# Spreading the write-back of cast weights over four uses in a hybrid decoder block on eight cores

### What is the reference?

```python
def swiglu(x, w1, w3, w2):
    return (jax.nn.silu(x @ w1) * (x @ w3)) @ w2

# x (8, 4096, 1024) float32; D_FF 2816; w_in 1024 x 2560; w_out 1024 x 1024
h = h + 0.5 * swiglu(rmsnorm(h, ffn1_norm), ffn1_w1, ffn1_w3, ffn1_w2)
u = rmsnorm(h, mix_norm)
u_pool, q, k, v, g = split(u @ w_in)
a = pool_mixer(u_pool, pool_w, pool_scale)   # trailing means over 2, 4, 8, 16 positions, a linear map per group
b = retention(q, k, v, g, ret_norm)          # rotary q and k, 4 heads of 128, chunks of 128, decaying state
h = h + concatenate([a, b]) @ w_out
h = h + 0.5 * swiglu(rmsnorm(h, ffn2_norm), ffn2_w1, ffn2_w3, ffn2_w2)
return rmsnorm(h, final_norm)
```

### Which lines change?

Block k is now written to the scratch tensor at its use number k mod 4 (counted from 0) in place of its first use. Up to and including that use it is cast anew from the float32 weights; after it, it is read from the scratch tensor. The writes are issued four stream positions later than the block's own place (LAG). At the start GpSimd casts only four blocks, then waits for x and the first gain vector before it casts the other seven of the ring; the other constants and gain vectors are loaded from ScalarE's queue between gate/up blocks of the first tile, and the rope table and x rows of tile 1 at stream position 30. From tile 1 on, the x rows of the next tile are issued between the loads of projection blocks (in, k = 4, 6, 8) instead of all four right behind the load of the first a1 block. GpSimd casts the a1 blocks that come after the projections in two portions inside its rotary work.

```diff
--- before.py
+++ after.py
@@ -22,6 +22,7 @@
 EPS = 1e-6
 NSTREAM = 80
 NS = 11
+LAG = 4
 
 
 def build_nc(ntiles=S // T):
@@ -229,16 +230,23 @@
         enqueue("b2", last)
         place = {key: n for n, key in enumerate(stream)}
         blk_no = [stage_base[st] + k for st, _, k in stream]
-        first_use = {}
-        for n, k in enumerate(blk_no):
-            first_use.setdefault(k, n)
-
-        cast_slots = [n % NS for n in first_use.values()]
+
+
+        use_no = [blk_no[:n].count(k) for n, k in enumerate(blk_no)]
+        stored_at = {k: min(k % 4, NT - 1) for k in range(NSTREAM)}
+        store_n = {k: n for n, k in enumerate(blk_no) if use_no[n] == stored_at[k]}
+        cast_list = [n for n, k in enumerate(blk_no) if use_no[n] <= stored_at[k]]
+        cast_set = set(cast_list)
+        store_set = set(store_n.values())
 
         def is_cast(n):
-            return first_use[blk_no[n]] == n
+            return n in cast_set
+
+        def is_stored(n):
+            return n in store_set
 
         n_cast = [sum(is_cast(m) for m in range(n % NS, n + 1, NS)) for n in range(len(stream))]
+        n_store = [sum(is_stored(m) for m in range(n % NS, n + 1, NS)) for n in range(len(stream))]
         n_load = [n // NS + 1 - n_cast[n] for n in range(len(stream))]
 
         def slot_read(n):
@@ -254,8 +262,8 @@
         def free_slot(e, n):
             if n >= NS:
                 e.wait_ge(*slot_read(n - NS))
-                if is_cast(n - NS):
-                    e.wait_ge(wb_sem[n % NS], 16 * n_cast[n - NS])
+                if is_stored(n - NS):
+                    e.wait_ge(wb_sem[n % NS], 16 * n_store[n - NS])
 
         def cos_sin(rp, c):
             cos4 = rp[:, c, 0:64].unsqueeze(1).unsqueeze(1).broadcast_to([128, H, 2, 64])
@@ -809,16 +817,27 @@
                 if r == 12:
                     take_pool(ti, 3)
 
-            for i in range(1, 4):
-                e.dma_start(out=gain_t[i][:], in_=gains[i].partition_broadcast(128)).then_inc(g_sem[i], 16)
+            e.dma_start(out=gain_t[0][:], in_=gains[0].partition_broadcast(128)).then_inc(g_sem[0], 16)
             e.wait_ge(s_eps, 1)
             for tt in range(NTT):
                 norm1(0, tt)
             evict_T(xnT, 0, 0, 0)
             evict_T(xnT, 0, 2, 0)
-            e.wait_ge(c_sem, 80)
             for f in range(NF):
                 silu(0, 0, f)
+                if f == 1:
+                    e.dma_start(out=gain_t[1][:], in_=gains[1].partition_broadcast(128)).then_inc(g_sem[1], 16)
+                if f == 4:
+                    e.dma_start(out=mask_t[:], in_=c_mask).then_inc(c_sem, 16)
+                    e.dma_start(out=fac_t[:], in_=c_fac).then_inc(c_sem, 16)
+                    e.dma_start(out=gc_t[:], in_=c_gc).then_inc(c_sem, 16)
+                    e.dma_start(out=pscale_t[:], in_=pscale).then_inc(c_sem, 16)
+                    e.dma_start(out=retg_b[:], in_=retg.partition_broadcast(128)).then_inc(c_sem, 16)
+                if f == 10:
+                    e.dma_start(out=gain_t[2][:], in_=gains[2].partition_broadcast(128)).then_inc(g_sem[2], 16)
+                if f == 16:
+                    e.dma_start(out=gain_t[3][:], in_=gains[3].partition_broadcast(128)).then_inc(g_sem[3], 16)
+            e.wait_ge(c_sem, 80)
             norm_mix(0, 0)
             norm_mix(0, 1)
             evict_T(xmT, nm_idx(0), 0, 0)
@@ -1057,13 +1076,13 @@
                 norm1(0, tt)
             evict_T(xnT, 0, 1, 0)
             evict_T(xnT, 0, 3, 0)
+            for f in range(NF):
+                act(0, 0, f)
             e.wait_ge(c_sem, 80)
             for hh in range(H):
                 r = e.tensor_scalar(out=retg_b[:, hh * 128:(hh + 1) * 128], in0=retg_b[:, hh * 128:(hh + 1) * 128],
                                     scalar1=fac_t[:, hh:hh + 1], scalar2=None, op0=ALU.mult)
             r.then_inc(s_rg, 1)
-            for f in range(NF):
-                act(0, 0, f)
             for i in range(1, 4):
                 e.wait_ge(g_sem[i], 16)
             for tt in range(NTT):
@@ -1137,12 +1156,11 @@
                 final_norm(ti, 3)
 
         def gpsimd_program(e):
-            cast_list = sorted(first_use.values())
             done = [0]
 
 
             def cast_upto(n):
-                while done[0] < NSTREAM and cast_list[done[0]] < n:
+                while done[0] < len(cast_list) and cast_list[done[0]] < n:
                     m = cast_list[done[0]]
                     done[0] += 1
                     free_slot(e, m)
@@ -1185,6 +1203,10 @@
                     e.dma_start(out=y[r0:r0 + 128, :], in_=hbuf[ti % 2][:, tt, :]).then_inc(o_sem[ti % 2][tt], 16)
 
             e.dma_start(out=ident[:], in_=c_ident).then_inc(id_sem, 16)
+            cast_upto(4)
+            e.wait_ge(g_sem[0], 16)
+            for tt in range(NTT):
+                e.wait_ge(x_sem[0][tt], 16)
             cast_upto(NS)
             e.dma_start(out=bands[:], in_=c_bands).then_inc(pw_sem, 16)
             e.dma_start(out=poolw_t[:], in_=pool_w.rearrange("g c e -> c g e")).then_inc(pw_sem, 16)
@@ -1194,6 +1216,9 @@
                 cast_upto(place[("in", i, 0)] + NS)
                 for c in range(NTT):
                     rope_q(i, c)
+                    if c == 2:
+                        cast_upto(place[("in", i, 4)] + NS)
+                cast_upto(place[("in", i, 6)] + NS)
                 if i == 0:
                     e.wait_ge(s_rg, 1)
                 for c in range(NTT):
@@ -1225,35 +1250,38 @@
 
             for tt in range(NTT):
                 load_x(0, tt)
-            e.dma_start(out=gain_t[0][:], in_=gains[0].partition_broadcast(128)).then_inc(g_sem[0], 16)
-            e.dma_start(out=mask_t[:], in_=c_mask).then_inc(c_sem, 16)
-            e.dma_start(out=fac_t[:], in_=c_fac).then_inc(c_sem, 16)
-            e.dma_start(out=gc_t[:], in_=c_gc).then_inc(c_sem, 16)
-            e.dma_start(out=pscale_t[:], in_=pscale).then_inc(c_sem, 16)
-            e.dma_start(out=retg_b[:], in_=retg.partition_broadcast(128)).then_inc(c_sem, 16)
-            load_rope(0)
             for n in range(len(stream)):
                 s = n % NS
                 st, ti, k = stream[n]
-                if is_cast(n):
-                    e.wait_ge(cast_sem[s], 16 * n_cast[n])
-                    e.dma_start(out=scr[blk_no[n]], in_=ring[s][:]).then_inc(wb_sem[s], 16)
-                else:
+                m = n - LAG
+                if m >= 0 and is_stored(m):
+                    e.wait_ge(cast_sem[m % NS], 16 * n_cast[m])
+                    e.dma_start(out=scr[blk_no[m]], in_=ring[m % NS][:]).then_inc(wb_sem[m % NS], 16)
+                if not is_cast(n):
                     free_slot(e, n)
-                    m = first_use[blk_no[n]]
-                    e.wait_ge(wb_sem[m % NS], 16 * n_cast[m])
+                    m = store_n[blk_no[n]]
+                    e.wait_ge(wb_sem[m % NS], 16 * n_store[m])
                     e.dma_start(out=ring[s][:], in_=scr[blk_no[n]]).then_inc(ring_sem[s], 16)
-                if n == 10:
+                if n == 30:
+                    load_rope(0)
                     for tt in range(NTT):
                         load_x(1, tt)
                 if (st, k) == ("b1", 0) and ti >= 1:
                     load_rope(ti)
-                m = n - NS + 1
-                if m >= 0 and stream[m][0] == "in" and stream[m][2] == 0 and 1 <= stream[m][1] < last:
-                    for tt in range(NTT):
-                        load_x(stream[m][1] + 1, tt)
+                if st == "in" and 1 <= ti < last:
+                    if k == 4:
+                        load_x(ti + 1, 0)
+                        load_x(ti + 1, 1)
+                    if k == 6:
+                        load_x(ti + 1, 2)
+                    if k == 8:
+                        load_x(ti + 1, 3)
+            for n in range(len(stream) - LAG, len(stream)):
+                if is_stored(n):
+                    e.wait_ge(cast_sem[n % NS], 16 * n_cast[n])
+                    e.dma_start(out=scr[blk_no[n]], in_=ring[n % NS][:]).then_inc(wb_sem[n % NS], 16)
             for s in range(NS):
-                e.wait_ge(wb_sem[s], 16 * sum(1 for m in cast_slots if m == s))
+                e.wait_ge(wb_sem[s], 16 * sum(1 for m in store_set if m % NS == s))
             for b in range(2):
                 for tt in range(NTT):
                     e.wait_ge(o_sem[b][tt], 16 * ((NT + 1 - b) // 2))
```

### Where does the old version spend its time?

How to read it: one execution, slowest core, us unless ns; L and a number is a source line. 1 busy time by engine, 2 the same in 40 slices (tenths; PEclk the granted TensorE clock), 3 DMA queues, 4 the chain that set the end, 5 groups by cost and what they waited for, 6 DMA issues and landing times.

```text
span 2535.7 us, 36283 instructions; the slowest of 8 cores (2514.1 to 2535.7 us)
## 1 busy us (share of the span) xinstructions
PE 2371.7 (94%) x12188; PEld 1119.8 (44%) x12188; DVE 807.0 (32%) x1301; ACT 793.3 (31%) x1521; POOL 248.4 (10%) x313
## 2 busy tenths in 40 slices
PE   3958999689999899999999989999999999999997
PEld 1424444235444454444444444444544444444443
DVE  1105232034331523215232342324332152352322
ACT  2104522016221452214522153312622145235211
POOL 1014001021000300003000120003000030030000
PEclk9979999899999999999999999999999999999999
DMA  9999559994443643536435454445344364344361
GB/s 204 231 221 235 156 144 219 220 258 147 154 148 127 208 141 114 184 131 213 141 109 191 146 182 143 156 149 194 133 138 161 114 224 142 137 150 142 123 212 64
DMA packets 119409, 418.76 MB, mean 165 GB/s; under 512 B 13760, under 2 KB 17984, under 8 KB 119232
## 3 DMA queue, kind: packets, MB, share of 16 engines
q1 hardware_dynamic: 101856, 355.58, 41.3%
q0 software_dynamic: 16944, 59.28, 12.6%
q10 hardware_dynamic: 432, 1.57, 0.2%
HBM read 400.17 MB, written 58.72 MB: 181 GB/s over the span
## 4 chain that ended last, share of the span: by engine, by line
PE 78%; DMA 15%; issue 2%; ACT 2%; DVE 1%; SPq 1%; POOL 0%; DVEq 0%; ACTq 0%; POOLq 0%
PE ps L305 42%; PE ps L316 22%; DMA ring<-wf 8%; PE ps L328 5%; PE ps L535 4%; DMA scr<-ring 4%; DMA h<-x 3%; PE ps L287 2%; ACT xnb L641 1%; SPq L1245 1%; SPq L1240 1%; ACT v_tok L695 1%; PE ps L440 0%; DVE R L960 0%; PE ps L421 0%
## 5 line engine op out<-in xcount | busy, mean ns | idle before, releaser
L305 PE MATMUL ps<-xnT,ring 128*128 128x512 bf16 x5632 | 1247.3, 380 | 20.0 <-DMA ring<-wf 14.4
L305 PEld LDWEIGHTS ps<-xnT,ring 128*128 128x128 bf16 x5632 | 547.2, 98 | 668.2 <-issue 34.5
L316 PE MATMUL ps<-ring,actT 128*128 128x512 bf16 x2816 | 633.6, 386 | 45.3 <-DMA ring<-wf 45.3
L914 DVE TENSOR_TENSOR actT<-silu,ps 128x512 bf16<-128x512 f32 x352 | 241.5, 686 | 1000.3 <-PE ps L305 876.4
L316 PEld LDWEIGHTS ps<-ring,actT 128*128 128x128 bf16 x2816 | 276.9, 99 | 384.7 <-issue 70.0
L681 ACT ACTIVATE silu<-ps 128x512 f32<-128x512 f32 x352 | 210.3, 598 | 692.3 <-PE ps L305 684.7
L328 PE MATMUL ps<-ring,xmT 128*128 128x512 bf16 x1280 | 301.7, 389 | 0.2 <-issue 0.2
L920 DVE SCALAR_TENSOR_TENSOR h<-ps,h 128x512 f32<-128x512 f32 x128 | 88.4, 691 | 499.8 <-PE ps L316 499.8
L641 ACT ACTIVATE xnb<-h 128x1024 bf16<-128x1024 f32 x96 | 101.8, 1060 | 369.3 <-DVE h L920 129.8
L328 PEld LDWEIGHTS ps<-ring,xmT 128*128 128x128 bf16 x1280 | 125.1, 100 | 139.8 <-issue 13.4
L1185 POOL DMA_DIRECT2D y<-h x32 | 17.4, 545 | 1599.1 <-DVE h L900 1599.1
(11 more groups left out here) (73 smaller groups left out, 1152.8 us busy)
## 6 DMA issues: line engine op xcount, KB each, us to landing
ring<-scr SPq DMA_DIRECT2D x560, 512.0 KB, 4.0
ring<-wf POOLq DMA_DIRECT2D x80, 512.0 KB, 24.3
scr<-ring SPq DMA_DIRECT2D x80, 512.0 KB, 11.7
h<-x SPq DMA_DIRECT2D x32, 512.0 KB, 13.4
y<-h POOLq DMA_DIRECT2D x32, 512.0 KB, 3.7
rope<-c_rope SPq DMA_DIRECT2D x8, 256.0 KB, 4.3
gain<-gains ACTq DMA_DIRECT2D x3, 512.0 KB, 11.1
gain<-gains SPq DMA_DIRECT2D x1, 512.0 KB, 25.5
```

The costliest lines, as they stand in the source:

```text
L305: r = e.matmul(out=psum[2 * (f % 2) + half][:], lhsT=w[:, half, kc, :], rhs=xnT[:, kc, :], start=(kc == 0), stop=(kc == KC - 1))
L316: r = e.matmul(out=psum[4 + tt][:], lhsT=actT[:, f, tt * 128:(tt + 1) * 128], rhs=w[:, m % 4, :], start=(f == 0), stop=(f == NF - 1))
L914: e.tensor_tensor(out=actT[:, f, :], in0=silu_t[f % 2][:], in1=psum[2 * (f % 2) + 1][:], op=ALU.mult).then_inc(s_act, 1)
```

### How long did it take before?

| | |
|---|---|
| time, median of 3 | 2543.08 us (2541.84 to 2543.27) |
| the profiled execution's own time | 2537.25 us |
| its span, slowest core (core 5) | 2535.7 us |
| spans of all cores | 2514.1 to 2535.7 us |
| TensorE (PE) busy | 2371.7 us, 94% |
| VectorE (DVE) busy | 807.0 us, 32% |
| ScalarE (ACT) busy | 793.3 us, 31% |
| GpSimd (POOL) busy | 248.4 us, 10% |
| HBM read / written | 400.17 MB / 58.72 MB |

### Faster or slower?

Faster: a run takes 2.5% less time than it did.

The kernel took 2478.86 us (median) against 2543.18 us for the kernel before: ratio 0.9745, 95% interval 0.9726 to 0.9764. That is 64 us less. In some executions of every kernel the cores of one die show a lower granted clock (0.81 in place of 0.98 at worst) and take longer, as in one of the four of the kernel after, at 2917.44 us; ratios and the readings of traces leave such dies out, and the other three executions took 2476.5 to 2479.43 us.

The account below looks back on a forecast made before the run. The prediction took transfers, not TensorE, to bound both stretches of first uses. It summed 2543 - 80 (fewer stores there) + 11 (waits from recasting) - 5 (spaced x rows) = 2469 us, range 2435 to 2508.

Parts of the forecast that it names:

- Main cause: First uses, a1(0), b1(0) (212 us) and a2(0), b2(0) (168 us): bound by transfers, not by TensorE.
- Price per block: Taken from a2(0), b2(0): 3.5 us per cast block, 1.5 us per 512 KB store, 5.0 us per first use with store.
- way to a slower kernel: Casting queue can't use what stores leave free, 25 and 51 recast blocks 1.5 us late: about 2600 us, chance slower 0.07.
- Second stretch: a2(0) and b2(0): 33 first uses, each 1.1 us cheaper, save 36 us; still bound by transfers at 3.9 us per block.
- First stretch: a1(0) and b1(0): loses about 29 stores of 1.5 us, 44 us.
- TensorE's earlier start: Start of the kernel: worth little while the transfers set the pace; no separate size given.
- Casting again: 25 loads in a1(1), wo(0), b1(1) and about 51 in the first full tile become casts: 11 us of new waits.
- average share: DMA share rises to about 0.93 in a1(1), wo(0), b1(1) and 0.91 in the first full tile; room on average.
- GpSimd issues the casts between its rotary work: With a ring of only 11 blocks, the reason given for putting 11 us of new waits on recasting.
- Spaced x rows: Spacing them relieves ScalarE, behind which TensorE waits 31.3 us; counted as 5 us less.
- two stretches of first uses: a1(0), b1(0) and a2(0), b2(0) together: 80 us less, from 44 and 36 us.

### Why was the prediction right in direction and size, and where its terms missed?

The forecast was 2469 us, 74 us less; measured 2478.86 us, 64 us less, inside the range of 2435 to 2508. It summed -44 us for the stretch of the first tile's first FFN, -36 us for the first use of the second FFN, +11 us of new waits from casting blocks again, and -5 us from the spaced x rows.

- **Main cause, right and shown.** The kernel was limited by transfers wherever weights were used for the first time, and writing each block back at once took DMA time there. Undoing that alone (every block stored at its first use, all else as changed) gave 2521.32 us, so the spread is worth 42 us net. With the old write traffic put back as writes of an unrelated tile that no buffer waits for, the time went to about 2555 us and both stretches to 205 and 208 us, within 5 us of their length with the real stores (206 and 213 us). It is traffic; the buffers waiting for their write-backs account for some 5 us at most. The other 22 us of the 64 come from the rest of the change, the spaced x rows above all (below).

- **Price per block, right.** The prediction worked with 3.5 us of all 16 engines per cast block of 1 MB and 1.5 us per stored block, from the queues' shares. In the kernel after, between 358 and 470 us, the casting queue alone shows it:

```profile
q0 software_dynamic: 4247, 15.46, 87.0%
q1 hardware_dynamic: 1173, 4.23, 10.1%
```

  That is 97.4 us for 15.46 MB of bfloat16, 3.3 us per block. Per block this is 1.05 MB read, about 318 GB/s. The Trainium skill (HBM Reference, Specifications (TRN2)) gives about 358 GB/s per core when both cores of a pair stream, by which a cast block would be an estimated 2.9 us; the trace is somewhat slower, and its 3.3 us is the figure to use. This also disposes of the forecast's way to a slower kernel, that the casting queue couldn't use the room: it rose from 62.6% to 87.0% of the engines' time. (Its figure of about 2600 us doesn't follow from its own terms: 25 and 51 blocks late by 1.5 us each are 114 us on top of 2543, so 2657 us.)

- **Second stretch, right size, but no longer bound by transfers.** 36 us forecast for the first use of the second FFN; from the output projection of tile 0 to the input projection of tile 1, which holds it, it is 30.5 us against the kernel before and 35.5 us against the kernel with only the stores put back. Why those two references differ by 5 us there was not looked into. The forecast let a block cost 3.9 us there, above the 3.45 us that TensorE needs for it, and so kept the stretch bound by transfers. But TensorE was busy for 172 of the 177 us, and its waits for casts fell to 5.0 us from 28.4 us: TensorE itself is nearly the limit now.

- **First stretch, right mechanism, size missed.** 44 us forecast, 33 measured, 27 of them by the stores alone. The failing step is the number of stores: all 29 that leave the stretch were counted at 1.5 us. But in the kernel after, TensorE's last wait for a cast is for the 28th block (22 of gate/up and the sixth of the down projection, whose first 128 tokens need all blocks of the first half one after the other); behind it, 112 matmuls and the transposes run without a wait for a cast and take 46 us, with the old stores (all else as changed) as with the spread ones. Before that point only 21 stores fall away (28 blocks less the 7 still stored), and it moved by 27 us, from 160 to 133 us: 1.3 us per store. The other 6.5 us lie behind it: the kernel before took 53 us there, with one more wait of 3.89 us for a cast. What in the rest of the change removed them was not isolated.

- **TensorE's earlier start, right.** It was called worth little. It came 17 us earlier (from 30.65 to 13.37 us). In the kernel that has it with the old stores, the wait for the 28th block ends at 160.05 us, where the kernel before has 159.84, and the output projection of tile 0 starts at 338.7 us, where the kernel before has 338.6.

- **Casting again, missed by a factor of three.** 11 us were put down; against the kernel without recasts, tiles 1 to 3 lose 15.9, 11.3 and 4.7 us, 32 us in all. The average share was forecast at 0.93 for the stretch from gate/up of tile 1 to its down projection and at 0.91 for the first full tile; it came out at 0.86 and 0.81 (222 to 358 us and 481 to 793 us of the kernel after). So there was room, and indeed no time is lost from the output projection on (169.3 us in every tile, before and after). What failed is the step from "GpSimd issues the casts between its rotary work" to a price: the loss isn't weights cast too late. It runs through the y stores. GpSimd works its program in order and issued four casts, which wait for the down projection, ahead of the y stores. The first y store was issued 7 us later for it, and in the queue that both share the y stores took 16.2 to 18.5 us to land, against 3.2 to 6.4 us with these stores put ahead of the casts. The x rows of the next tile must wait for them: ScalarE waited 19.57 us for an x row in order, and TensorE 16.6 us for ScalarE in tile 1 and 11.1 us in tile 2. In tile 3 SyncE's queue, also in order, stood 26.6 us for a y row with loads of weight blocks behind it, and TensorE waited 6.7 us for a block. Putting the y stores ahead of those casts gave 2468.49 us, 10 us less, and took 14.5 of the 32 us away in the trace. The rest wasn't isolated. The Trainium skill (DMA: Bandwidth & Descriptors, SWDGE vs HWDGE vs iDMA) states that a cast during a transfer can only be issued from GpSimd. All 200 casts of this kernel do go through that queue, and so do the y stores, which cast nothing; issuing the y stores from another engine wasn't tried.

- **Spaced x rows, undersized by a factor of four.** 5 us forecast; with the four rows loaded together again the kernel took 2499.85 us, so they are worth 21 us. The forecast named the wait that they relieve, 31.3 us of TensorE on ScalarE in six pieces, and took 5 us of it without a reason; most of it was to be had. Most of the 21 us doesn't hang on the recasts: between the kernel before and the one with every block stored at its first use, where nothing is cast twice, the six full tiles lost 21.7 us from input to output projection (781.8 to 760.1 us). With recasts the same six stretches differ by 24.5 us between rows together and rows spaced. The wait on ScalarE is longer with recasts and rows together (64.8 us), but the time lost with it is only 3 us more. The 21.7 us comes from two kernels that differ in more than the x rows; the 21 us of the whole kernel is from the x rows alone.

The total came out near in part by luck. The two stretches of first uses were put 16 us too high (80 against 64). The recasts were put 21 us too low and the spaced x rows 16 us too low, and these two misses nearly cancel: together the forecast had them at +6 us, and the six full tiles came out 10.6 us longer than in the kernel before.

### What carries over to other kernels?

When a stretch is limited by transfers, count only the transfers that stand before the last wait of the bottleneck engine in it; here that was 21 of 29 stores. And check whether the bottleneck engine becomes the limit once they are gone, as TensorE did in the second stretch. Work that can wait (here a write-back of a cached copy) may be moved to later stretches with room even if that means fetching more bytes in total (62.9 MB more here). Then look at what the added transfers are queued behind and ahead of in the issuing engine's program: an average share below 1 (0.81 here) says nothing of a store that lands 12 us later behind four casts in its queue, nor of the load that waits for this store, nor of what is queued behind that load.

### What did the runs show of the hardware that was not expected?

A casting queue can occupy 87.0% of the 16 DMA engines' time by itself (358 to 470 us of the kernel after), at 3.3 us per block of 1 MB read. A store of 512 KB issued behind four such casts in the same queue took 16.2 to 18.5 us to land, and 3.2 to 6.4 us ahead of them. And four matmuls of 512 columns took 1.86 us instead of 1.02 in the starved part of the first down projection, where the granted clock of TensorE was 0.77 on average between 120 and 150 us (0.94 in the 30 us before); both levels, 2.4 and 1.2 GHz, alternate there.

```profile
90.00:120.00 30.00, 24.49 (x105) 10.30 (x103) 5.60 (x11) 3.59 (x6) 3.70 (x7) 0.94 1.03 192
120.00:150.00 30.00, 21.81 (x84) 8.94 (x85) 2.58 (x4) 0.00 (x0) 0.07 (x1) 0.77 0.97 207
```
